# Second phase of a mixer layer: values two units behind the scores, swapped PSUM banks, row sums partly on TensorE

## The edit

- The values of unit k-2 follow the scores of unit k; there are eight `PT` buffers.
- Values and side work swap between `psO` and `psM` from block to block, and each side item takes a whole 1024-wide buffer.
- The adds of a block's first two units become one; its last 2 or 3 units (`OFF`) are not added on VectorE but summed on TensorE by bf16 matmuls with ones into the row sum's bank.
- Row and gate products are cut in groups of 2 to 4 matmuls, spread over the units; the copy out of the values' bank is in two halves. `vup`'s first half stands between the scores and the values.

```diff
-    for U in range(160):
-        plan.append(("S", U + 1))
-        plan += side.get(U, [])
-        plan.append(("unit", U))
+OFF = [2, 3, 3, 2, 2, 2, 2, 2]
+NPT = 8
+FOUR = [(0, (0, 1, 2, 3)), (1, (0, 1, 2, 3)), (1, (4, 5, 6, 7)), (0, (4, 5, 6, 7))]
+SIX = [(0, (0, 1, 2)), (0, (3, 4, 5)), (1, (0, 1, 2)), (1, (3, 4, 5)), (1, (6, 7)), (0, (6, 7))]
...
+    for pb in range(1, 8):
+        k0 = 20 * pb + 2
+        put("act", k0, "oca", pb - 1, 0)
+        put("act", k0 + 1, "oca", pb - 1, 1)
+        put("pe", k0 + 2, "rsum", pb - 1)
+        put("act", k0 + 2, "rln", pb - 1)
+        put("mid", k0 + 4, "vup", pb - 1, 0)
+        put("pe", k0 + 4, "vup", pb - 1, 1)
+        put("dve", k0 + 4, "vup", pb - 1)
+        put("act", k0 + 4, "rex", pb - 1)
+        put("dve", k0 + 6, "vmix", pb - 1)
+        rows = ROWS_OF[pb]
+        for n, r in enumerate(rows):
+            groups, first = (FOUR, min(k0 + 5 + 5 * n, 156)) if len(rows) == 3 else (SIX, k0 + 6 + 7 * n)
...
+        def side_bank(name):
+            return vbuf[(ITEM_PB[name] + 1) % 2]
...
+            def open_side(name):
+                pe.wait_ge(M_done, ITEM[name])
+                pb = ITEM_PB[name]
+                if pb > 0:
+                    pe.wait_ge(a_oc, 2 * pb)
...
+            def p_wait(U):
...
+                elif U % 20 == 0:
+                    pe.wait_ge(M_done, BEFORE_PB[pb])
+                    if pb > 1:
+                        pe.wait_ge(a_oc, 2 * (pb - 1))
...
+            def rsum(pb, out, units, hh, start, last):
+                h = H0 if hh == 0 else H1
+                if start:
+                    pe.matmul(out[:, h], lhsT=ones_f[:, :], rhs=accD[pb % 2][:, h], start=True, stop=False,
+                              skip_group_check=True)
+                for U in units:
+                    ins = pe.matmul(out[:, h], lhsT=ones_b[:, :], rhs=PT[U % NPT][:, h], start=False,
+                                    stop=last and U == units[-1], skip_group_check=True)
+                return ins
...
+            for k in range(2, 160):
+                s_wait(k)
+                pe.wait_ge(a_exp, k - 1)
+                scores(k)
+                for step in SIDE["mid"].get(k, ()):
+                    side(step)
+                p_wait(k - 2)
+                values(k - 2)
+                for step in SIDE["pe"].get(k, ()):
+                    side(step)
...
+                if c == 0 or summed_on_pe(U):
+                    continue
+                dve.wait_ge(a_exp, U + 1)
+                ad = accD[pb % 2]
+                if c == 1:
...
+                    dve.tensor_tensor(out=ad[:, :], in0=PT[(U - 1) % NPT][:, :], in1=PT[U % NPT][:, :],
+                                      op=ALU.add).then_inc(v_acc, 1)
```

More of the change, by code:

```diff
@@ L74 @@
     PLAN_A += group_plan(_g)
-def side_plan():
[L79 to L90, removed]
-    for k in range(8):
[L92 to L111, removed]
-    return side
@@ L115, in make_plan_b @@
-def make_plan_b():
-    plan = []
-    side = side_plan()
-    for U in range(160):
-        plan.append(("S", U + 1))
-        plan += side.get(U, [])
-        plan.append(("unit", U))
[L122 to L130, removed]
+ROWS_OF = {1: (0, 1), 2: (2, 3), 3: (4, 5), 4: (6, 7), 5: (8, 9), 6: (10, 11, 12), 7: (13, 14, 15)}
@@ new lines, with side_items @@
+OFF = [2, 3, 3, 2, 2, 2, 2, 2]
+NPT = 8
+FOUR = [(0, (0, 1, 2, 3)), (1, (0, 1, 2, 3)), (1, (4, 5, 6, 7)), (0, (4, 5, 6, 7))]
+SIX = [(0, (0, 1, 2)), (0, (3, 4, 5)), (1, (0, 1, 2)), (1, (3, 4, 5)), (1, (6, 7)), (0, (6, 7))]
+def side_items():
+    out = [(("gate", 0), 0), (("gate", 1), 0)]
+    for pb in range(1, 8):
+        out += [(("rsum", pb - 1), pb), (("vup", pb - 1), pb)] + [(("row", r), pb) for r in ROWS_OF[pb]]
+    return out + [(("rsum7", 0), 7), (("rsum7", 1), 7)]
+ITEMS = side_items()
@@ new lines, with put @@
+ITEM = {name: n for n, (name, _) in enumerate(ITEMS)}
+ITEM_PB = dict(ITEMS)
+BEFORE_PB = [sum(1 for _, pb in ITEMS[:-2] if pb < b) for b in range(9)]
+def side_plan():
+    side = {e: {} for e in ("mid", "pe", "act", "dve")}
+    def put(e, k, *step):
+        side[e].setdefault(k, []).append(step)
+    for j in range(2):
+        for n, (ph, kcs) in enumerate(FOUR):
+            put("pe", 10 + 5 * j + n, "prod", ("gate", j), ph, kcs)
+        put("dve", 13 + 5 * j, "gate", j)
+    for pb in range(1, 8):
+        k0 = 20 * pb + 2
[11 more added lines that the diff above has]
+            groups, first = (FOUR, min(k0 + 5 + 5 * n, 156)) if len(rows) == 3 else (SIX, k0 + 6 + 7 * n)
+            for m, (ph, kcs) in enumerate(groups):
+                put("pe", first + m, "prod", ("row", r), ph, kcs)
+            last = first + len(groups) - 1
+            put("dve", last, "row", r)
+            if r < 15:
+                last += r < 4
+                put("act", last + 2, "ysq", r)
+                put("act", last + 3, "yrs", r)
+                put("dve", last + 4, "yfin", r)
+    for k in range(8):
+        put("dve", 24 + 5 * k, "wog", k)
+    return side
@@ L133, with adds_for, adds_of, summed_on_pe @@
+SIDE = side_plan()
+def adds_for(U):
+    pb, c = U // 20, U % 20
+    return sum(19 - OFF[b] for b in range(pb)) + max(c, 1)
+def adds_of(pb):
+    return sum(19 - OFF[b] for b in range(pb + 1))
+def summed_on_pe(U):
+    return U % 20 >= 20 - OFF[U // 20]
 class Tables:
     def __init__(self):
-        self.F, self.T, self.M = {}, {}, {}
+        self.F, self.T = {}, {}
         for st in PLAN_A:
@@ L152, in __init__ @@
                 self.T[st] = len(self.T)
[L153 to L162, removed]
 TB = Tables()
@@ L215, in build_program @@
         ones_f = sb("ones_f", [128, 128], F32)
+        ones_b = sb("ones_b", [128, 128], BF16)
         cv_f, sc_f = sb("cv_f", [128, 16], F32), sb("sc_f", [128, 16], F32)
@@ L241, in build_program @@
         b_s = sb("b_s", [128, 512], BF16, sa)
-        ones_b = sb("ones_b", [128, 128], BF16, sa)
         csq = [sb("csq%d" % i, [128, 1024], BF16, sa) for i in range(2)]
@@ L267, in build_program @@
         wo_st = [sb("wo_st%d" % i, [128, D], F32, sv) for i in range(2)]
+        PT += [sb("PT%d" % i, [128, 1024], BF16, sv) for i in range(4, NPT)]
         w_og = w_gate
@@ L300, in build_program @@
         tbank = [psM[:, 0:512].bitcast(BF16), psM[:, 512:1024].bitcast(BF16)]
-        mbank = [psM[:, 0:512], psM[:, 512:1024]]
-        rbank = [psA[0], psA[1], psO, psM]
+        vbuf = [psO, psM]
+        rbank = [psA[0], psA[1], psM, psO]
         d_cv, d_small, d_csk, d_gv, d_kvg, d_uqr = (sem("d_cv"), sem("d_small"), sem("d_csk"), sem("d_gv"),
@@ L367, in tfull, with m_seen @@
             return TB.T[name] + 1
[L369 to L373, removed]
+        def m_seen(name):
+            return ITEM[name] + 1
+        def side_bank(name):
+            return vbuf[(ITEM_PB[name] + 1) % 2]
         def x_tile(n):
@@ L637, in tensor_program, with s_wait @@
                               stop=True).then_inc(F_full, 1)
-            def scores(U):
+            LO, HI = slice(0, 64), slice(64, 128)
+            H0, H1 = slice(0, 512), slice(512, 1024)
+            def s_wait(U):
                 b, pair, c = U // 40, (U // 20) % 2, U % 20
@@ L657, in scores @@
                     pe.wait_ge(v_qr, 2 * b + 2)
[L658 to L661, removed]
-                    q0 = b * 2048 + (2 * pair + hh) * 512
[L663 to L668, removed]
@@ L669, in scores @@
-                ins.then_inc(S_full, 1)
[L671 to L694, removed]
+            def scores(U):
+                b, pair, c = U // 40, (U // 20) % 2, U % 20
+                k0, r0 = c * 128, b * 1024 + pair * 512
+                Qr, ps = (QrR if c < 16 else QrU), psA[U % 2]
+                for hh, h in enumerate((H0, H1)):
+                    q0 = b * 2048 + (2 * pair + hh) * 512
+                    pe.matmul(ps[:, h], lhsT=ckvT[:, k0:k0 + 128], rhs=QpT[:, q0:q0 + 512], start=True, stop=False)
+                for half, h in ((LO, H0), (HI, H1)):
+                    ins = pe.matmul(ps[:, h], lhsT=KrT[half, k0:k0 + 128], rhs=Qr[half, r0:r0 + 512],
+                                    start=False, stop=True)
+                ins.then_inc(S_full, 1)
@@ new lines, in p_wait, with values @@
+            def p_wait(U):
+                pb = U // 20
+                if U == 0:
+                    for i in (4, 5):
+                        pe.wait_ge(F_done[i], max(v // 6 + 1 for v in TB.F.values() if v % 6 == i))
+                elif U % 20 == 0:
+                    pe.wait_ge(M_done, BEFORE_PB[pb])
+                    if pb > 1:
+                        pe.wait_ge(a_oc, 2 * (pb - 1))
+            def values(U):
+                pb, c = U // 20, U % 20
+                for h in (H0, H1):
+                    ins = pe.matmul(vbuf[pb % 2][:, h], lhsT=ckv_tok[:, c * 128:(c + 1) * 128],
+                                    rhs=PT[U % NPT][:, h], start=(c == 0), stop=(c == 19))
+                ins.then_inc(e_pv, 1)
```

(270 more changed lines are left out.)

45 lines of the change are left out of this document (removed).

## The computation

```
logits = q_nope . k_nope + q_rope . k_rope      # per head; 2048 queries, 2048 + 512 keys
p      = softmax(logits * ATTN_SCALE)           # one softmax over all 2560 keys
attn   = p @ v                                  # v expanded from the 128-wide latent ckv
y      = concat([a_out, attn * silu(g_b)]) @ w_o
x      = x + gate * y
return rmsnorm(x, final_g)
```

## Baseline

| | before |
|---|---|
| time, median of 3 | 618.9 us |
| the profiled execution, span of its slowest core | 617.4 us |
| spans of its cores | 614.1 to 617.4 us |
| busy, whole span: TensorE, VectorE, ScalarE | 87%, 69%, 61% |
| busy of 20 us in 360 to 380: TensorE, VectorE, ScalarE | 18.17, 19.38, 13.56 us |
| busy of 20 us in 480 to 500: TensorE, VectorE, ScalarE | 19.62, 15.66, 14.23 us |
| granted clock of TensorE, 320 to 600 us | 1.00 |
| add into `accD` (L1323), 1024 wide | 1222 ns |
| cast into `accD` (L1320), 1024 wide | 683 ns |
| exponential (L967), 1024 wide | 1023 ns |
| output row half (L1368), 512 wide | 689 ns |

### One profiled run, no edit

The page is one execution under the profiler, slowest core; times in us unless marked ns, Lnnn a source line. Parts: engine busy times, 40 slices in busy tenths (PEclk is TensorE's granted clock), DMA queues, the critical chain, the costliest instruction groups (busy, mean ns, idle before and its releaser), DMA issues.

```text
span 617.4 us, 9748 instructions; the slowest of 8 cores (614.1 to 617.4 us)
## 1 busy us (share of the span) xinstructions
PE 539.2 (87%) x2780; PEld 225.2 (36%) x2780; DVE 429.1 (69%) x585; ACT 376.0 (61%) x590; POOL 74.3 (12%) x71
## 2 busy tenths in 40 slices
PE   0139978989989999998999988999999999999985
PEld 0123434534444445443233322333333333333332
DVE  2232592676475386265767999998979788797876
ACT  3114676964664764463655666667776776777643
POOL 1433510710410510510000000000000000000000
PEclk9999988999999999999899999999999999999998
DMA  8999944070130100057940344120412121031244
GB/s 223 337 325 337 343 94 137 1 162 1 19 136 1 19 1 2 0 77 108 214 115 4 100 136 137 54 84 1 136 36 98 40 70 70 0 104 34 94 121 162
DMA packets 20050, 63.76 MB, mean 103 GB/s; under 512 B 4512, under 2 KB 5408, under 8 KB 17952
## 3 DMA queue, kind: packets, MB, share of 16 engines
q1 hardware_dynamic: 15264, 57.11, 28.7%
q0 software_dynamic: 4736, 6.03, 7.2%
HBM read 58.29 MB, written 10.88 MB: 112 GB/s over the span
## 4 chain that ended last, share of the span: by engine, by line
PE 64%; DVE 13%; issue 8%; DMA 6%; ACT 5%; POOL 2%; SPq 1%; DVEq 0%; ACTq 0%; POOLq 0%
PE p_O L687 10%; PE p_A L663 9%; PE p_A L456 9%; PE p_M L738 8%; PE p_A L667 6%; DVE s_accD L1323 4%; PE p_O L456 4%; DMA s_sgb<-w_ada 4%; PE p_A L465 2%; PE p_M L492 2%; POOL s_sga L1445 2%; DMA s_QpT<-w_ada 2%; DVE s_xn L1050 2%; PE p_A L446 2%; PE p_M L711 2%
## 5 line engine op out<-in xcount | busy, mean ns | idle before, releaser
L967 ACT ACTIVATE s_PT<-p_A 128x1024 bf16<-128x1024 f32 x160 | 163.6, 1023 | 89.3 <-PE p_A L667 63.8
L1323 DVE TENSOR_TENSOR s_accD<-s_accD,s_PT 128x1024 f32<-128x1024 f32 x152 | 185.8, 1222 | 19.9 <-ACT s_PT L967 10.3
L687 PE MATMUL p_O<-s_PT,s_ckv_tok 128*128 128x512 bf16 x320 | 96.2, 382 | 7.3 <-ACT s_PT L967 4.9
L663 PE MATMUL p_A<-s_QpT,s_ckvT 128*128 128x512 bf16 x320 | 96.0, 382 | 1.9 <-DVE s_aout L1281 1.7
L1124 DVE TENSOR_REDUCE s_ss<-s_sga 128x4 f32<-128x512 f32 x20 | 13.6, 684 | 55.6 <-POOL s_sga L1445 55.6
L667 PE MATMUL p_A<-s_QrR,s_KrT 64*128 64x512 bf16 x256 | 50.5, 391 | 0.0
L663 PEld LDWEIGHTS p_A<-s_QpT,s_ckvT 128*128 128x128 bf16 x320 | 31.0, 98 | 41.0 <-issue 4.8
L687 PEld LDWEIGHTS p_O<-s_PT,s_ckv_tok 128*128 128x128 bf16 x320 | 24.9, 97 | 49.3 <-issue 33.3
L478 PE MATMUL p_A<-s_sc_b,s_hT 128*128 128x2 bf16 x128 | 4.5, 165 | 36.3 <-POOL s_hT L1431 21.0
L1445 POOL TENSOR_TENSOR s_sga<-s_vt 128x512 f32<-128x512 f32 x20 | 22.5, 1125 | 93.5 <-ACT s_vt L862 93.5
L667 PEld LDWEIGHTS p_A<-s_QrR,s_KrT 64*128 64x128 bf16 x256 | 12.3, 93 | 55.1 <-issue 55.1
(11 more groups left out here) (286 smaller groups left out, 862.8 us busy)
## 6 DMA issues: line engine op xcount, KB each, us to landing
s_xres<-xs SPq DMA_DIRECT2D x15, 512.0 KB, 5.2
ys<-s_yres SPq DMA_DIRECT2D x12, 512.0 KB, 3.6
s_xin<-xs SPq DMA_DIRECT2D x8, 512.0 KB, 5.4
s_wo_st<-w_o SPq DMA_DIRECT2D x8, 512.0 KB, 4.5
s_xin<-xp SPq DMA_DIRECT2D x4, 512.0 KB, 8.7
s_QpT<-w_ada SPq DMA_DIRECT2D x2, 1024.0 KB, 11.7
s_aout<-w_ada SPq DMA_DIRECT2D x2, 1024.0 KB, 14.7
s_sgb<-w_ada SPq DMA_DIRECT2D x2, 1024.0 KB, 20.1
```

Source lines behind the costliest of these rows:

```text
L663: pe.matmul(ps[:, hh * 512:(hh + 1) * 512], lhsT=ckvT[:, k0:k0 + 128], rhs=QpT[:, q0:q0 + 512], start=True, stop=False)
L687: ins = pe.matmul(psO[:, hh * 512:(hh + 1) * 512], lhsT=ckv_tok[:, c * 128:(c + 1) * 128], rhs=PT[U % 4][:, hh * 512:(hh + 1) * 512], star ...
L967: act.activation(out=PT[U % 4][:, :], in_=psA[U % 2][:, :], func=AF.Exp).then_inc(a_exp, 1)
L1323: dve.tensor_tensor(out=ad[:, :], in0=ad[:, :], in1=PT[U % 4][:, :], op=ALU.add).then_inc(v_acc, 1)
```

## A guess before measuring

The prediction took TensorE to bound the second phase and summed 7.7 + 4 - 16 - 1.5 to about minus 6 us, 613 us; it forecast 613.5 us, range 606 to 619, with 0.74 for faster.

## Measured

Slower: a run takes 1.1% more time than it did.

The changed kernel takes 625.8 us (median of 4 runs, 625.35 to 626.98) beside 619.4 us of the kernel before on the same chip (618.62 to 620.54): ratio 1.0107, 95% interval 1.0091 to 1.0123. It is 1.1% slower. The profiled execution spans 621.4 to 624.3 us over the cores, against 614.1 to 617.4. Executions in which one die ran slower than the other (three of the 20 of the experiments' kernels, with 0.82 to 0.90 as the mean granted clock of that die's cores) are left out of every ratio and every median here.

The account below looks back on a forecast made before the run.

Parts of the forecast that it names:

- Who bounds the phase: Second phase: TensorE bounds it, at 1.29 us a unit without side work; ScalarE and VectorE only delay it.
- The added work: Second phase: 18 adds move to TensorE as 36 matmuls of 0.215 us, plus 7.7 us.
- The removed waits: Second phase: TensorE's waits for exponentials and adds, about 16 us, should nearly vanish, minus 16 us.
- The new waits at block starts: Each block's start: the row sum must wait for two half copies, about 0.6 us, seven times, plus 4 us.
- The end: End of the phase: the last row sum's 1.6 us wait for VectorE goes, entered as minus 1.5 us.
- The strongest rival of the prediction: Side bank drains and block handovers: some 14 TensorE waits of 1 us or so, 623 us; chance of slower 0.12.

## Afterwards

### Why the prediction was wrong

It forecast 613.5 us (606 to 619), faster, and the time was 625.8 us, 1.1% slower. A wait of TensorE for the two half copies at each block's start was named in it, but not what makes that wait long, and its size was off by nearly a factor of three. Point by point:

- **Who bounds the phase.** It said TensorE, at 1.29 us a unit. This was right. After the change units without side work cost exactly 1.29 us, and VectorE, with 28 us less to do, was not the limit.
- **The added work: plus 7.7 us.** Right: 36 matmuls at 0.2155 us are 7.8 us. The Trainium skill, "TensorE: Matmul & The Clock Gate", section "Wait — 56ns, not 53.3ns?", gives 215.7 ns from start to start for 512 columns at 2.4 GHz. The trace agrees, with 0.2155 us.
- **The removed waits: minus 16 us.** Mis-sized. It took a row sum's float32 part as 1.39 us by reading a wait into its 1.98 us. It costs 1.79 to 1.82 us from start to start at its seven places, and 0.93 + 0.86 us in the new kernel. It also counted six value expansions where there are seven (0.43 us each). TensorE's own work was so some 3 us more and the waits 3 us less: 13.4 us from 300 us to the last values, by start to start beyond the usual cost. Nearly all of them did go. It put the phase's start at 294.6 us, where the first score matmul stands at 290.14; the granted clock was 0.50 from 291.6 to 298.5 us before and from 291.9 to 298.7 us after, so this part is nearly the same in both kernels.
- **The new waits at block starts: seven of 0.6 us, plus 4 us. This is the step that failed.** It counted the two half copies and the exponentials between them, and left out what else stood in ScalarE's queue there: the square sum (1.05 + 0.19 us) and root (0.41 us) of the block's last row. That row ends at the very unit at which the next block begins. The waits were 0.43 us at the first block start, which has no such row, and 1.39 to 2.05 us at the other six: 11.0 us. Three further waits of 0.60 to 0.75 us for a drain of the side bank, the one 1024-wide buffer through which all side work now goes, add 2.1 us.
- **The end: minus 1.5 us.** The wait of the last row sum for VectorE's add (1.75 us start to start) did go, but at the same place the sum now waits 1.35 us for the drain of row 15 out of the bank that it shares.

With the measured sizes the sum is 7.8 + 11.0 + 2.1 - 13.4 - 0.4 = plus 7.1 us, where the prediction's was minus 5.8. Of the 12.9 us between them 7.0 are the block starts, 2.1 the drains, 2.6 the removed waits and 1.1 the end. The traces say the same: from the first score matmul to the last group of matmuls it is 318.5 us before (290.14 to 608.66) and 325.3 us after (290.29 to 615.62), 6.8 us more.

The main cause of the slower time is thus the 11.0 us in which TensorE waited, at the starts of the blocks, for ScalarE's copy of the finished block's values, on top of 7.8 us of added matmuls. Against them stood 13.8 us of old waits that went (13.4 in the phase, 0.4 net at its end). This is shown and not only argued: with the square sum, the root and the final scaling of a block's last row moved behind the copies and nothing else, those waits fell to 3.1 us and the kernel took 618.2 us, ratio 0.9974 (0.9960 to 0.9987) to the kernel before, 8.2 us less than the change as it was. With the added matmuls alone taken back in seven of eight blocks the kernel took 623.2 us, 3.5 us less and not 6.9, since VectorE then came late at two block starts (2.08 and 1.72 us) and after the first of them TensorE ran some 3.4 us at half its clock, which cost 1.5 us more. With both it took 615.8 us, ratio 0.9927.

The strongest rival of the prediction, waits of TensorE for drains and handovers that end at 623 us, came nearest to what happened. It gave drains and handovers 1 us or so each, some 14 in all. The drains cost 2.1 us, in three places, and the handovers from ScalarE 11.0, in seven.

What stays open is how much of the old waits the lag of two units removed and how much the eight buffers; no run parts them.

### What to carry to other kernels

When a step of the leading engine is made to wait for a copy or a drain, list everything that stands in the copying engine's queue between the data's arrival and that copy, small items and those of the block before included. Their sum is the wait, and a step on nobody's critical path (here a 1.05 us square sum) belongs behind the copy. Moving work from a busy engine to the bounding one can pay only in the stretches where the busy engine comes last, here the ends of two blocks out of eight. When reading a floor out of a timeline, take a group's cost from start to start at several places before calling a part of it a wait.

### What the hardware showed that was not expected

- A wait of TensorE may or may not cost it its clock, and neither its length nor its place in the program decided. In the kernel with the square sum moved and the added matmuls taken back, a wait of 2.07 us (364 to 366 us, on the slowest core) was followed by a granted clock of 0.50, that is 1.2 GHz, from 366.4 to 369.2 us, and a wait of 2.41 us that ended at 405 us by 1.00, that is 2.4 GHz. With the matmuls taken back alone, a wait of 2.08 us at the same place was followed by 0.50 as well, and one of 1.72 us that ended at 405 us was followed by 1.00. In one and the same execution of the changed kernel the wait at the last block start, 2.05 us on its slowest core, was followed by 1.00 on that core and four others and by 0.50 for 3.4 us on three (cores 1, 5 and 7, at 561 to 565 us). The rows do not say what told them apart.
- With all eight cores in dense matmuls the granted clock of the changed kernel's slowest core was 1.00 in every 20 us window from 300 to 600 us, and the mean over the whole span was 0.983 to 0.988 by core.
- A sum that mixes a float32 matmul and bf16 matmuls in one accumulation costs no more than its parts: 0.93 us for the first float32 half, 0.86 us for the second and 0.43 us for each two bf16 ones, 2.66 us for a whole sum of two halves and two units. With the bf16 ones taken out the float32 part alone took 1.79 us.
